# Picking rows for four experts at a time, adding back in two parts, and handing weight slots back at transposes

### What is the reference?

```python
def expert_block(args):
    xb, e = args
    h = jax.nn.silu(xb @ w1[e]) * (xb @ w3[e])     # 1024 -> 512
    return h @ w2[e]                               # 512 -> 1024

ys = lax.map(expert_block, (xs, chunk_expert)).reshape(n_slots, d)
ys = ys * slot_gate[:, None].astype(ys.dtype)
return jax.ops.segment_sum(ys, slot_tok, num_segments=n_tok + 1)[:n_tok]
```

### What does the change do?

Rows are picked for two pairs (a duo, four experts) at once, with 256 columns a matmul in place of 128, ahead of every even pair; the buffer `x_turned` doubles. `combine` is split by output half. The gates' transposes move ahead of those of the hidden rows; one half of `combine` of the pair before stands between the two, the other half behind them, with the picking for the next duo after odd pairs. ScalarE and VectorE follow that order. A transpose can hand a weight slot back.

```diff
--- before.py
+++ after.py
@@ -525,7 +525,7 @@
         sq_scr = wb_.take(D)
 
         placed, gated = wb_.take(NT, EXPERTS * CAP), wb_.take(NT, EXPERTS * CAP)
-        x_turned = wb_.take(2, KD * P)
+        x_turned = wb_.take(2, KD * 2 * P)
         h_silu, h_rows, h_turned = wb_.take(2, 512), wb_.take(2, 512), wb_.take(2, 512)
         y_out, gates_turned = wb_.take(2, D), wb_.take(2, T)
         assert max(most_a, wb_.most) <= 25100 and sm.most <= 900, (most_a, wb_.most, sm.most)
@@ -534,7 +534,8 @@
 
         fills = {vring: 8 * EXPERTS, sring: 4 * EXPERTS}
         per_layer = {sem_hidden_silu: 4 * EXPERTS, sem_hidden_ready: EXPERTS, sem_hidden_used: EXPERTS, sem_gated: 1}
-        for s_ in (sem_rows_turned, sem_rows_turned_s, sem_h_rows, sem_h_turned, sem_y_left, sem_y_right, sem_gates_turned):
+        per_layer[sem_rows_turned] = per_layer[sem_rows_turned_s] = PAIRS // 2
+        for s_ in (sem_h_rows, sem_h_turned, sem_y_left, sem_y_right, sem_gates_turned):
             per_layer[s_] = PAIRS
 
         def make_up(eng, c, start, sent, filled=(), emptied=()):
@@ -642,6 +643,9 @@
                 ins = nc.tensor.transpose(out, in_, ident)
                 if inc is not None:
                     ins.then_inc(inc, 1)
+                elif release[0]:
+                    ins.then_inc(slot_used, 1)
+                    release[0] -= 1
 
             def weights():
                 i = nload[0]
@@ -1128,15 +1132,17 @@
                 nload[0], release[0] = loads_before, pending
                 with pe.Else():
 
-                    def pair_rows(pair):
-
-                        for ring, k0 in ((sring, 0), (vring, 4)):
+                    def duo_rows(duo):
+
+                        for q in range(4):
+                            ring = (sring, vring)[q % 2]
                             bank = ring.fill(pe)
-                            for i in range(4):
+                            for i in range(2):
+                                k = 2 * q + i
                                 for t in range(NT):
-                                    mm(bank[:, i * P:(i + 1) * P], x[:, t, (k0 + i) * P:(k0 + i + 1) * P],
-                                       placed[:, t, pair * P:(pair + 1) * P], t == 0, t == NT - 1,
-                                       ring.full if i == 3 and t == NT - 1 else None)
+                                    mm(bank[:, i * 2 * P:(i + 1) * 2 * P], x[:, t, k * P:(k + 1) * P],
+                                       placed[:, t, duo * 2 * P:(duo + 1) * 2 * P], t == 0, t == NT - 1,
+                                       ring.full if i == 1 and t == NT - 1 else None)
 
                     def pair_hidden(ring, pair):
 
@@ -1145,43 +1151,47 @@
                             w = weights()
                             for k in range(4):
                                 for i in range(2):
-                                    at = (4 * half + k) * P + CAP * i
-                                    mm(bank[CAP * i:CAP * i + CAP, :], x_turned[:, pair % 2, at:at + CAP], w[:, 4 * i + k, :],
+                                    at = (4 * half + k) * 2 * P + (pair % 2) * P + CAP * i
+                                    mm(bank[CAP * i:CAP * i + CAP, :], x_turned[:, pair // 2 % 2, at:at + CAP], w[:, 4 * i + k, :],
                                        half == 0 and k == 0, half == 1 and k == 3,
                                        ring.full if half == 1 and k == 3 and i == 1 else None)
                             used()
 
-                    def combine(pair):
-
-                        pe.wait_ge(sem_gates_turned, c(sem_gates_turned))
-                        for cc, ready in ((0, sem_y_left), (1, sem_y_right)):
-                            pe.wait_ge(ready, c(ready))
-                            for t in range(NT):
-                                bank = vring.fill(pe)
-                                mm(bank, gates_turned[:, pair % 2, t * P:(t + 1) * P],
-                                   y_out[:, pair % 2, cc * 512:(cc + 1) * 512], inc=vring.full)
-
-                    pair_rows(0)
+                    def combine(pair, cc):
+
+                        if cc == 0:
+                            pe.wait_ge(sem_gates_turned, c(sem_gates_turned))
+                        ready = (sem_y_left, sem_y_right)[cc]
+                        pe.wait_ge(ready, c(ready))
+                        for t in range(NT):
+                            bank = vring.fill(pe)
+                            mm(bank, gates_turned[:, pair % 2, t * P:(t + 1) * P],
+                               y_out[:, pair % 2, cc * 512:(cc + 1) * 512], inc=vring.full)
+
+                    duo_rows(0)
                     for pair in range(PAIRS):
-                        pe.wait_ge(sem_rows_turned_s, c(sem_rows_turned_s))
-                        pe.wait_ge(sem_rows_turned, c(sem_rows_turned))
+                        if pair % 2 == 0:
+                            pe.wait_ge(sem_rows_turned_s, c(sem_rows_turned_s))
+                            pe.wait_ge(sem_rows_turned, c(sem_rows_turned))
                         pair_hidden(sring, pair)
-                        if pair:
-                            combine(pair - 1)
                         pair_hidden(vring, pair)
-                        if pair + 1 < PAIRS:
-                            pair_rows(pair + 1)
-                        pe.wait_ge(sem_h_rows, c(sem_h_rows))
-                        bank = sring.fill(pe)
-                        for i in range(4):
-                            tr(bank[:, i * P:(i + 1) * P], h_rows[:, pair % 2, i * P:(i + 1) * P], ident,
-                               sring.full if i == 3 else None)
                         if pair == 0:
                             pe.wait_ge(sem_gated, c(sem_gated))
                         bank = sring.fill(pe)
                         for t in range(NT):
                             tr(bank[:, t * P:(t + 1) * P], gated[:, t, pair * P:(pair + 1) * P], ident,
                                sring.full if t == NT - 1 else None)
+                        if pair:
+                            combine(pair - 1, 0)
+                        pe.wait_ge(sem_h_rows, c(sem_h_rows))
+                        bank = sring.fill(pe)
+                        for i in range(4):
+                            tr(bank[:, i * P:(i + 1) * P], h_rows[:, pair % 2, i * P:(i + 1) * P], ident,
+                               sring.full if i == 3 else None)
+                        if pair:
+                            combine(pair - 1, 1)
+                        if pair % 2 and pair + 1 < PAIRS:
+                            duo_rows(pair // 2 + 1)
                         pe.wait_ge(sem_h_turned, c(sem_h_turned))
                         for ring in (sring, vring):
                             w = weights()
@@ -1192,7 +1202,8 @@
                                     mm(bank[CAP * i:CAP * i + CAP, :], h_turned[:, pair % 2, at:at + CAP], w[:, 4 * i + k, :],
                                        k == 0, k == 3, ring.full if k == 3 and i == 1 else None)
                             used()
-                    combine(PAIRS - 1)
+                    combine(PAIRS - 1, 0)
+                    combine(PAIRS - 1, 1)
                     make_up(pe, c, start, (), filled=(vring, sring))
 
 
@@ -1594,7 +1605,16 @@
                             act.sem_inc(event, 1)
                             c(event)
 
-                        moved(x_turned[:, 0, 0:512], 512, sem_rows_turned_s)
+                        def duo_in(duo):
+
+                            for q in (0, 2):
+                                bank = sring.take(act)
+                                A(x_turned[:, duo % 2, q * 512:(q + 1) * 512], bank, ACT.Copy).then_inc(sring.empty, 1)
+                                act.wait_ge(sring.empty, c(sring.empty))
+                            act.sem_inc(sem_rows_turned_s, 1)
+                            c(sem_rows_turned_s)
+
+                        duo_in(0)
                         for pair in range(PAIRS):
                             b = pair % 2
                             bank = sring.take(act)
@@ -1605,10 +1625,10 @@
                             act.wait_ge(sring.empty, c(sring.empty))
                             act.sem_inc(sem_hidden_silu, 1)
                             c(sem_hidden_silu)
-                            if pair + 1 < PAIRS:
-                                moved(x_turned[:, 1 - b, 0:512], 512, sem_rows_turned_s)
+                            moved(gates_turned[:, b, :], T, sem_gates_turned)
                             moved(h_turned[:, b, :], 512, sem_h_turned)
-                            moved(gates_turned[:, b, :], T, sem_gates_turned)
+                            if pair % 2 and pair + 1 < PAIRS:
+                                duo_in(pair // 2 + 1)
                             moved(y_out[:, b, 0:512], 512, sem_y_left)
                         for _ in range(2):
                             act.wait_ge(sem_h_rows, c(sem_h_rows))
```

(21 more changed lines are left out.)

### What did one profiled run look like?

The page is one execution under the profiler, slowest core; times in us unless marked ns, Lnnn a source line. Parts: engine busy times, 40 slices in busy tenths (PEclk is TensorE's granted clock), DMA queues, the critical chain, the costliest instruction groups (busy, mean ns, idle before and its releaser), DMA issues.

```text
span 2030.2 us, 20102 instructions
## 1 busy us (share of the span) xinstructions
PE 1812.9 (89%) x8392; PEld 1265.0 (62%) x8392; DVE 610.0 (30%) x1083; ACT 371.3 (18%) x712; POOL 29.8 (1%) x38
## 2 busy tenths in 40 slices
PE   7999899989998999999887759999898976599997
PEld 5678788856787887768655444434486663344442
DVE  1344531121444522110446331111303274411113
ACT  2221311111223111001215201000102243101001
POOL 0020000000110000000000000000000000000000
PEclk9999998999999998998997869999898978799999
DMA  6333121314333122453121029999831210279995
GB/s 268 125 124 119 64 88 62 125 68 166 105 144 124 42 83 84 160 221 127 52 94 42 0 84 410 424 428 425 348 126 63 100 67 0 84 314 425 425 427 251
DMA packets 26148, 349.65 MB, mean 172 GB/s; under 512 B 2880, under 2 KB 3008, under 8 KB 5056
## 3 DMA queue, kind: packets, MB, share of 16 engines
q1 hardware_dynamic: 24320, 338.21, 41.8%
q0 software_dynamic: 1728, 10.04, 1.4%
HBM read 347.19 MB, written 1.05 MB: 172 GB/s over the span
## 4 chain that ended last, share of the span: by engine, by line
PE 83%; DVE 8%; ACT 6%; issue 2%; DMA 0%; DVEq 0%; ACTq 0%; SPq 0%
PE to_scalar L634 50%; PE to_vector L634 32%; ACT work L1207 1%; ACT work L1230 1%; PE to_scalar L642 1%; ACT work L1217 1%; ACT work L1219 1%; DMA param<-in_param_a 0%; ACT work L1592 0%; DVE work L2041 0%; DVE work L2043 0%; DVE x L2186 0%; DVE x L2189 0%; PE to_vector L642 0%; DVE work L2038 0%
## 5 line engine op out<-in xcount | busy, mean ns | idle before, releaser
L634 PE MATMUL to_scalar<-xT,weights 128*128 128x256 f32 (+2 forms) x2848 | 638.5, 386 | 4.6 <-DVEq L1971 2.8
L634 PEld LDWEIGHTS to_scalar<-xT,weights 128*128 128x128 f32 (+2 forms) x2848 | 540.6, 191 | 96.9 <-issue 7.6
L634 PE MATMUL to_vector<-weights,work 128*64 128x512 f32 (+1 forms) x1024 | 287.4, 600 | 15.2 <-DVE work L2172 11.8
L634 PE MATMUL to_vector<-work 128*128 128x128 f32 (+6 forms) x1120 | 214.1, 352 | 57.9 <-ACTq L1476 23.5
L634 PEld LDWEIGHTS to_vector<-work 128*128 128x128 f32 (+2 forms) x1120 | 160.4, 209 | 110.7 <-issue 35.9
L634 PEld LDWEIGHTS to_vector<-weights,work 128*64 128x64 f32 (+1 forms) x1024 | 105.3, 152 | 191.6 <-issue 187.4
L634 PE MATMUL to_scalar<-weights,work 128*64 128x512 f32 x768 | 171.1, 594 | 10.0 <-ACTq L1594 8.2
L1207 ACT ACTIVATE work<-to_scalar 128x512 f32<-128x512 f32 (+1 forms) x146 | 87.2, 597 | 495.5 <-PE to_scalar L634 435.3
L634 PEld LDWEIGHTS to_scalar<-weights,work 128*64 128x64 f32 x768 | 54.4, 137 | 112.7 <-issue 100.1
L634 PE MATMUL to_scalar<-weights,xT 128*128 128x256 f32 (+1 forms) x320 | 103.6, 485 | 6.9 <-ACT work L1207 6.9
L634 PEld LDWEIGHTS to_scalar<-weights,xT 128*128 128x128 f32 x320 | 64.4, 202 | 43.7 <-issue 37.3
(11 more groups left out here) (241 smaller groups left out, 1213.3 us busy)
## 6 DMA issues: line engine op xcount, KB each, us to landing
weights<-in_stream SPq DMA_DIRECT2D x156, 2048.0 KB, 10.0
weights<-in_stream SPq DMA_DIRECT2D x2, 1680.0 KB, 14.8
weights<-in_stream SPq DMA_DIRECT2D x2, 1328.0 KB, 9.6
const<-in_const_b POOLq DMA_DIRECT2D x1, 2184.0 KB, 10.5
const<-in_const_a POOLq DMA_DIRECT2D x1, 2048.0 KB, 9.4
work<-in_ln_g POOLq DMA_DIRECT2D x4, 512.0 KB, 14.4
work<-in_ln_b POOLq DMA_DIRECT2D x4, 512.0 KB, 17.7
weights<-in_stream SPq DMA_DIRECT2D x2, 1024.0 KB, 5.2
```

Source lines behind the costliest of these rows:

```text
L634: ins = nc.tensor.matmul(out, lhsT, rhs, start=start, stop=stop)
```

### How fast was the old version?

| what | before |
|---|---|
| time, median of 3 runs | 2031.59 us (2026.2 to 2031.81) |
| time of the profiled execution | 2031.98 us |
| its span | 2030.2 us |
| PE busy | 1812.9 us (89%) |
| DVE busy | 610.0 us (30%) |
| ACT busy | 371.3 us (18%) |
| moved by DMA | 349.65 MB, mean 172 GB/s |
| chain that ended last | PE 83%, DVE 8%, ACT 6%, issue 2% |

### Faster or slower?

Change in run time: +1.3%.

The changed kernel takes 2055.06 us (median of 4 runs, 2049.29 to 2057.23); the kernel before takes 2028.89 us beside it (2023.78 to 2031.81). The ratio is 1.0127, 95% interval 1.0094 to 1.0161: slower by 26 us. I had forecast 2031 us.

What follows compares the result with a forecast made beforehand. The prediction took TensorE and the DMA as both full in the expert stages. Per stage it summed -3.3 + 3.1 = -0.2 us, twice about -0.4 us, giving 2031 us, range 2025 to 2037.

Steps and rivals of the forecast that it cites:

- Both TensorE and the DMA are full, so a shorter TensorE program gains little: Expert stages: TensorE never waits for weights, DMA never idles; a pair takes 29.54 us, its six loads 29.5 us.
- I had said 9: Expert stages: TensorE would save 9 us a stage if weights were there; keeping it all gave 2020 us, faster chance 0.2.
- The first picking doubles ahead of the first slot that is handed back and adds 3.1 to 3.5 us: Start of each expert stage: the doubled picking delays the whole weight stream; counted as +3.1 us a stage.
- The last load lands some 4 us before its matmuls, and 3.3 us of that can be taken: End of an expert stage: only the slack of about 4 us can be taken, counted as -3.3 us a stage.
- In the longer stretch without weights, 11 us on odd pairs, the DMA might run out of slots: Odd pairs of experts: all four slots fill and the DMA idles; slower case, chance 0.15, no size given.
- The order of adding back costs nothing by itself: Expert pairs: adding back covers the wait for ScalarE's 0.61 us copy, worth about 0.5 us a pair; no cost counted.
- a stream with a fixed pace: Expert stages: weights come at 4.93 us a load, counted from the first slot handed back.

### Why was the prediction wrong?

The cause of the 26 us is the stream of expert weights, which the change starts later and then interrupts. TensorE's program in a stage is shorter: with half of the weight bytes left out of the second stage it took 233.8 us there, against 241.4 us before and 253.2 us with the change and all bytes. The difference of 19.4 us between the last two is waiting for weights.

For the second stage the sum reads: the first load is issued 3.45 us later after the start of the stage (15.51 us against 12.06); from the landing of the first load to that of the last it takes 221.1 us (1805.1 to 2026.2) against 213.2 us (1796.0 to 2009.2), 7.9 us more; from there to the end 0.3 us more, and the first load itself takes 0.2 us longer. Together 11.9 us. The first stage adds 13.1 us.

Point by point:

- *Both TensorE and the DMA are full, so a shorter TensorE program gains little.* Right, and it is why the 11 us that TensorE can save behind the first picking brought nothing (from the first hidden matmul to the end, 1783.97 to 2017.77, it took 233.8 us before, and 1796.92 to 2019.61, 222.7 us, with the change and half the bytes; I had said 9).
- *The first picking doubles ahead of the first slot that is handed back and adds 3.1 to 3.5 us.* Right: 3.4 us in the second stage (10.05 against 6.67) and 3.3 us in the first. In the changed kernel its first matmuls run at a granted clock of 0.50, the 1.2 GHz level, and the last two of its four groups at 1.00, the 2.4 GHz level, as 1.73 us a group shows against 3.78. The Trainium skill, "TensorE: Matmul & The Clock Gate", section "Part 1: The HAM clock gate", has matmuls run at half speed at first and at full speed once the engine has been busy; the trace agrees.
- *The last load lands some 4 us before its matmuls, and 3.3 us of that can be taken.* This step failed in its size. I took the moment when the bytes stop for the landing. The last load of the kernel before was issued at 1998.7 and took 10.5 us, so it landed at 2009.2, and its matmuls start at 2010.69: 1.5 us of room. And even that was not taken: with the change 1.8 us lie between (2026.2 to 2028.04). TensorE's last wait is for the load two before the last, and from its use at 2016.56 TensorE has 11.5 us of its own work until it needs the last one, which lands 9.7 us after. So the forecast's saving of 3.3 us a stage came to nothing.
- *In the longer stretch without weights, 11 us on odd pairs, the DMA might run out of slots.* This is the step that failed most. I named it in half a sentence as a way to be slower and put nothing for it in the sum, with a chance of 0.15. It happens. In the second stage the DMA stops from 1909.5 to 1912.0 with a share of 0.06, and starts again at 295 GB/s in the next 2.5 us; a duo (two pairs, four experts) with such a hole takes 62.3 us, where two pairs took 59.1. Three such duos, at 62.2, 62.3 and 62.5 us, make 9.7 us in the second stage; the rest of the stage, with the longer first picking in it, is 2.2 us longer. With only the picking moved, so that the stretch was cut in two, the DMA's share over 60 us returned to 1.00, a duo took 59.1 us and the kernel 2044.08 us, 11 us less.
- *The order of adding back costs nothing by itself.* I had counted only its gain. With rows picked for one pair at a time and the new order kept, the kernel took 2038.55 us against 2029.86; with the picking for four alone it took 2041.46 us. In both the DMA's share is 0.97 to 1.00 and it moves 402 to 420 GB/s in stretches where it moved 426 or 427. The loss lies in short dips behind 12 us without an issued load, such as 282 and 347 GB/s in two windows of 2.5 us with rows picked for one pair at a time, and 308 and 315 GB/s with the picking for four alone.

The forecast treated the weights as a stream with a fixed pace that TensorE's order can't change. The pace holds only while slots come back early enough. The four slots hold 4 x 4.93 = 19.7 us of work for the DMA. After a wait for weights, TensorE in the changed kernel used the load in hand at 1891.82, the next one at 1906.63, and handed that slot back behind 1910.21: 18.4 us later. The bytes had run out at 1909.5, 17.7 us after 1891.82 and 2 us short of 19.7, because a landing trails the bytes; and from the hand-back to new bytes, 1910.2 to about 1912, went another 2 us. By these numbers a slot has to come back within some 15.7 us, which is 4 us less than 19.7; this is an estimate from one stretch. It is no safe limit: with rows picked for one pair at a time the same time was 15.1 us (1342.28 to 1357.33), and the DMA still dipped to 282 and 347 GB/s in the 5 us from 1357.5.

What is open: why the DMA moves less at a full busy share right after a late load (393 GB/s at 1.13, 295 at 1.03), and what the handing back at transposes is worth. That part was not tried alone. In the changed kernel the transposes of the gates hand back a slot at 1895.5 us and the next load is issued at 1895.8; the matmul that would have done so stands 0.37 us later, so it can't weigh much either way.

### What carries over to other kernels?

When the busy share of the DMA is 1.0 and the compute engine never waits for it, both are at the limit: a better order on the compute engine can gain little, and it can lose what it does to the stream. Then look at two things ahead of any saving: how much later the first buffer is handed back, and how long the longest stretch without handing one back becomes, measured from the last time that the engine waited for data, against buffers times the time of one load, less about 4 us for landing and restart here, an estimate from one stretch, and with a margin. Put work that needs no weights between the uses of weights in small pieces, not in one; cutting the stretch in two gave back 11 us here. A busy share averaged over tens of microseconds can hide such a hole when it is short; look at the GB/s in windows of half the time of a load.

### What did the runs show of the hardware?

A load is usable about 2 us after nearly all bytes have moved. Windows of the kernel before around its last load, and the answer on that load (issue and time to landing):

```profile
2003.00:2005.00 2.00, 1.71 (x8) 0.29 (x4) 0.15 (x1) 0.00 (x0) 0.00 (x0) 1.00 1.02 434
2005.00:2007.00 2.00, 0.87 (x6) 0.64 (x6) 0.54 (x1) 0.60 (x1) 0.00 (x0) 1.00 0.86 369
2007.00:2009.00 2.00, 1.96 (x10) 0.77 (x12) 0.00 (x0) 0.38 (x1) 0.00 (x0) 1.00 0.14 57
```

```profile
L578 SPq DMA_DIRECT2D weights<-in_stream x1: 328/328/328, 1998.7 to 1998.7; - x1
...
DMA to landing us min/median/max: 10.5/10.5/10.5
```

The share falls from 0.86 to 0.14 at 2007, and the load lands at 2009.2. The Trainium skill, "DMA: Bandwidth & Descriptors", section "Anatomy of one DMA", puts a fixed cost of about 2 us on a DMA issued from GpSimd and lays most of it to the confirmation of the last byte; these loads come from the sync engine, and the trace shows the same size. The Trainium skill, on the same page, section "Why a DMA increments its semaphore by 16 and not by 1", says that the engines finish independently and that only the full count means that all data has landed; the tail of 0.14 fits that.

A hole costs more than its idle time. The DMA stood still for some 2.4 us and moved 295 GB/s in the 2.5 us behind it, and a duo became 3.2 us longer. "DMA: Bandwidth & Descriptors" of the Trainium skill, section "Measured", gives 425 GB/s for a 16 MB load issued from GpSimd; the undisturbed stream here ran at 424 to 428 GB/s.
